# Eight-core diffusion backbone: when TensorE forms the sums of the second LayerNorm, and with how many buffers

## The chip, the cores and the metric

The kernel runs on the 8 cores of one Trainium2 chip. Each core works on its own tokens with the same weights and never speaks to the others. The metric is the device time of the slowest core, in microseconds (us). A core has five engines with a queue each: TensorE (PE, matmuls), VectorE (DVE), ScalarE (ACT), GpSimd (POOL) and SyncE (SP). They are kept in step by semaphores; an instruction that waits holds back all that is queued behind it on its engine.

## The reference, cut to what matters

```python
def _trunk_layer(x, mods, attend, w_in, w_pool, pool_scale, w_out, ln1_g, ln1_b,
                 w_up, conv_w, conv_b, w_down, ln2_g, ln2_b):
    sh1, sc1, g1, sh2, sc2, g2 = mods
    h = x * (1.0 + sc1) + sh1
    q, k, v, p = _project(h, w_in)
    attn = attend(q, k, v)
    pool = _pool_mixer(p, w_pool, pool_scale)
    mix = jnp.concatenate([attn, pool], axis=-1) @ w_out
    x = _layer_norm(DEEPNORM_ALPHA * x + g1 * mix, ln1_g, ln1_b)
    h = x * (1.0 + sc2) + sh2
    ff = _conv_ffn(h, w_up, conv_w, conv_b, w_down)      # up -> conv of width 3 -> silu(g) * a -> down
    x = _layer_norm(DEEPNORM_ALPHA * x + g2 * ff, ln2_g, ln2_b)
    return x, k, v
```

Four layers (DEPTH = 4) run one after the other. The width is 1024 and the inner width of the feed-forward part is 2816. A core has 1536 tokens: 512 of context ('P') and 1024 latent ones ('S').

## The kernel before, in words

**Layout.** `xT` (float32) and `hT` (bfloat16) hold the 1536 tokens as columns and the 1024 features as 8 chunks of 128 partitions. Tokens are treated in three blocks of 512, `tb` = 0 to 2 (block 0 is 'P', blocks 1 and 2 are 'S'). Every matmul of the parts below has 128 rows by 128 columns of weights and 512 moving columns.

**A layer** is, on TensorE, `stage_a` (query, key and value projections), `stage_b` (attention with the pooling mixer between), `proj_ln(l, 1)` (output projection and first LayerNorm), the up-projections of the feed-forward part with its first down-projection `down_a`, and `proj_ln(l, 2)` (the last eight chunks of the down-projection and second LayerNorm).

**`proj_ln`** has 24 steps `p`, `tb = p // 8`, `dc = p % 8`. On TensorE (line 670) a step is 8 matmuls into one of four PSUM banks (`HEAD_BANK`, 6, 7, 4, 5 in turn), called product `p`. VectorE adds it to `xT` (line 1087, `resid`). From the new `xT` ScalarE forms the square of the chunk in bfloat16 (line 854, tile `ysq`), and for each odd `p` GpSimd forms the sum of two neighbouring chunks (line 400, tile `ybf`). TensorE sums both over the 128 features by a matmul with a matrix of 1/1024 (`ones`): the pair sum gives the mean (line 636), the square gives the mean square (line 638). These are the norm sums of step `p` (`sums`): one matmul for even `p`, two for odd `p`. Before, they are issued ahead of product `p + 3`; there are three `ybf` and three `ysq` buffers.

**After the eight norm sums of a block** ScalarE squares the mean (line 837, `moments`, and copies it at line 839), VectorE forms the variance (line 1071), ScalarE the reciprocal root (lines 845, 847, `rstd`), VectorE (and partly GpSimd, line 408) centres and scales `xT` (lines 1105, 1115), and ScalarE writes `hT` (line 868), on which the next stage's matmuls rest.

**Last two norm sums.** Those of steps 22 and 23 are not issued in `proj_ln` but by `last_sums` inside the first tile of the next stage, ahead of its seventh matmul: in `stage_a` of the next layer (line 527) for `proj_ln(l, 2)`, in the first up-projection tile (line 689) for `proj_ln(l, 1)`. Those tiles need block 0 only. The first matmuls that need blocks 1 and 2 come later (line 499) and wait for `hT` of both.

**Ahead of `proj_ln(l, 2)`** GpSimd multiplies the two halves of the last up-projection tiles (`gate`, line 384), after a silu on ScalarE (line 909); both are queued ahead of the first square and the first pair sum. GpSimd also issues the weight DMAs (line 328) in this queue. VectorE computes the next layer's coefficients (`coef_next`, lines 949 to 954, small operations) after the residual of step 3 in layers 0 to 2.

Of the kernel before, what the change touches and what calls it, by code (L numbers as in the profile page):

```python
# [7 lines left out]
BF16 = mybir.dt.bfloat16  # L8
AF = mybir.ActivationFunctionType
ALU = mybir.AluOpType  # L10
# [18 lines left out]
MOD_AFTER = (1, 3, 5, 7, 9, 11, 13, 15, 16, 17, 19)  # L29
NP = 24  # L30
LAG_N = 12
POOL_CENT = {0: (), 1: (3,), 2: (1, 3)}
NORM_AT = {10 + i: (0, kind, j) for i, (j, kind) in enumerate((j, kind) for j in range(4) for kind in ('cent', 'mul'))}
NORM_AT.update({18 + i: (1, kind, j) for i, (j, kind) in enumerate((j, kind) for j in range(3) for kind in ('cent', 'mul'))})
# [110 lines left out]
def build_once(known):  # L145
# [23 lines left out]
    with ExitStack() as st:  # L169
# [65 lines left out]
        cur[0] = 6144  # L235
        lnm = [carve(512, F32) for _ in range(2)]
        lnq = [carve(512, F32) for _ in range(2)]
        ybf = [carve(256, BF16) for _ in range(3)]
        ysq = [carve(256, BF16) for _ in range(3)]

        S = {n: Ev(nc, st, known, n) for n in EVENTS}
        x_ld = {sg: [Ev(nc, st, known, 'x_ld_%s%d' % (sg, c)) for c in range(8)] for sg in 'PS'}
# [62 lines left out]
        def _(e):  # L305
# [88 lines left out]
            def pair_in(l, which, p):  # L394
                tb, dc = p // 8, p % 8
                cs = slice(tb * 512, (tb + 1) * 512)
                e.wait_ge(S['resid'].sem, S['resid'].at((l, which, tb, dc)))
                if p >= 7:
                    e.wait_ge(S['sums'].sem, S['sums'].at((l, which, p - 6)))
                e.tensor_tensor(out=ybf[p // 2 % 3], in0=xT[:, dc - 1, cs], in1=xT[:, dc, cs], op=ALU.add).then_inc(S['ybf'].sem, S['ybf'].did((l, which, p)))  # L400

            def centre(l, which, tb):
                e.wait_ge(S['stata'].sem, S['stata'].at((l, which, tb, 'mean')))
# [57 lines left out]
        def _(e):  # L461
            ctr = [0]

            def claim(t, bb):
                for p in banks.take(t, bb):
                    for name, event in banks.end(p):
                        e.wait_ge(S[name].sem, S[name].at(event))
# [46 lines left out]
            def stage_a(l):  # L514
                wq, wkv = v3(weights(('q', l)), 8), ring[rings.of(('kv', l))[0]][:, 0:2048].rearrange("p (a b) -> p a b", a=8)
                for step in range(len(UNITS)):
                    kind, c, sg = UNITS[step]
                    if step in (0, K_S):
                        wait_h(l - 1, 0 if l == 0 else 2, sg)
                    if step == K_P:  # L520
                        weights(('kv', l))
                    if step < K_P:
                        claim(('proj', l, step), [HEAD_BANK[step]])
                        for k in range(8):
                            if k == 6 and step == 0 and l > 0:
                                last_sums(l - 1, 2)
                            ins = e.matmul(ps[:, HEAD_BANK[step], :], wq[:, k, c * 128:(c + 1) * 128], hT[:, k, 0:512], start=k == 0, stop=k == 7)
                        ins.then_inc(S['proj'].sem, S['proj'].did((l, step)))
                        continue
                    s = SLOT_OF[step]  # L530
                    claim(('proj', l, step), [2 * s, 2 * s + 1])
                    if kind == 'q':
                        ins = feature_major(s, sg, lambda k: wq[:, k, c * 128:(c + 1) * 128], h_rhs, 8)
                    elif kind == 'k':
                        ins = feature_major(s, sg, lambda k: wkv[:, k, 0:128], h_rhs, 8)
                    elif sg == 'S':
                        o = flat(s).rearrange("p (a b) -> p a b", a=8)
                        for t in range(8):
                            for k in range(8):
                                ins = e.matmul(o[:, t, :], hT[:, k, 512 + t * 128:640 + t * 128], wkv[:, k, 128:256], start=k == 0, stop=k == 7)  # L540
                    else:
                        o = flat(s).rearrange("p (a b) -> p a b", a=4)
                        for t in range(4):
                            for k in range(8):
                                ins = e.matmul(o[:, t, :], hT[:, k, t * 128:(t + 1) * 128], wkv[:, k, 0:256], start=k == 0, stop=k == 7)
                    ins.then_inc(S['proj'].sem, S['proj'].did((l, step)))
                rings.ended(('q', l), ('proj', (l, Q_S3)))
                rings.ended(('kv', l), ('proj', (l, V_S)))
                passed[('q', l)] = passed[('kv', l)] = (l, 0, -1)
# [36 lines left out]
            def stage_b(l):  # L586
                wp = v3(ring[rings.of(('p', l))[0]], 8)
                spare = 0
                for n in range(STEPS if l == 0 else NU + LAG):
# [35 lines left out]
                    if l == 0 and n in MOD0_AT:  # L625
                        bk, spare = 6 + spare, 1 - spare
                        mod_piece(0, MOD0_AT[n], (0, 0, n), bk)

            def sums(l, which, p):
                tb, dc = p // 8, p % 8  # L630
                s0, s1 = (0, 1) if tb % 2 == 0 else (2, 3)
                if dc == 0:
                    claim(('sums', l, which, tb), [s0, s1])
                if dc % 2 == 1:
                    e.wait_ge(S['ybf'].sem, S['ybf'].at((l, which, p)))
                    e.matmul(ps[:, s0, :], ones[:], ybf[p // 2 % 3][:], start=dc == 1, stop=dc == 7)
                e.wait_ge(S['ysq'].sem, S['ysq'].at((l, which, p)))
                e.matmul(ps[:, s1, :], ones[:], ysq[p % 3][:], start=dc == 0, stop=dc == 7).then_inc(S['sums'].sem, S['sums'].did((l, which, p)))  # L638

            def last_sums(l, which):  # L640
                sums(l, which, NP - 2)
                sums(l, which, NP - 1)

            def proj_ln(l, which):
                if which == 1:
                    ws = [v3(weights(('out', l, i)), 8) for i in range(2)]
                else:
                    ws = [v3(weights(('dnb', l, i)), 8) for i in range(2)]
                for p in range(NP):
                    tb, dc = p // 8, p % 8  # L650
                    c0, bk = tb * 512, HEAD_BANK[p % 4]
                    if p >= 3:
                        sums(l, which, p - 3)
                    if dc == 0 and which == 1:
                        if l == 0:
                            e.wait_ge(S['turned'].sem, S['turned'].at((l, 4 * tb + 3)))
                        else:
                            for i in range(4):
                                e.wait_ge(S['landed%d' % i].sem, S['landed%d' % i].at((l, 4 * tb + i)))
                        e.wait_ge(S['poolT'].sem, S['poolT'].at((l, 3, 'P' if tb == 0 else 'S')))  # L660
                    elif dc == 0:
                        e.wait_ge(S['gated'].sem, S['gated'].at((l, 21, 'P' if tb == 0 else 'S')))
                    claim(('prod', l, which, tb, dc), [bk])
                    w = ws[dc // 4]
                    for k in range(8):
                        if which == 1:
                            rhs = qT[:, k, c0:c0 + 512] if k < 4 else poolT[:, k - 4, c0:c0 + 512]
                        else:
                            rhs = mT[:, k, c0:c0 + 512]
                        ins = e.matmul(ps[:, bk, :], w[:, k, (dc % 4) * 128:(dc % 4 + 1) * 128], rhs, start=k == 0, stop=k == 7)  # L670
                    ins.then_inc(S['prod'].sem, S['prod'].did((l, which, tb, dc)))
                sums(l, which, NP - 3)
                for i in range(2):
                    rings.ended((('out', 'dnb')[which - 1], l, i), ('prod', (l, which, 2, 3 + 4 * i)))
                    passed[(('out', 'dnb')[which - 1], l, i)] = (l, 1, -1) if which == 1 else (l + 1, 0, -2)

            def up(l, j, sg):
# [5 lines left out]
                if sg == 'P':  # L683
                    s = slot(('up', t))
                    for o, bk in ((0, 2 * s), (256, 2 * s + 1)):
                        for k in range(8):
                            if j == 0 and o == 0 and k == 6:
                                last_sums(l, 1)
                            ins = e.matmul(ps[:, bk, :], w[:, k, o + jj * 128:o + jj * 128 + 128], hT[:, k, 0:512], start=k == 0, stop=k == 7)  # L689
                    ins.then_inc(S['up'].sem, S['up'].did(t))  # L690
                    return
# [22 lines left out]
            for l in range(DEPTH):  # L714
# [16 lines left out]
                            nmod += 1  # L731
                proj_ln(l, 2)
                if l + 1 == DEPTH:
                    last_sums(l, 2)

        def bank(t):
            return banks.of(t)
# [2 lines left out]
        def _(e):  # L740
# [108 lines left out]
            def square_in(l, which, p):  # L849
                tb, dc = p // 8, p % 8  # L850
                e.wait_ge(S['resid'].sem, S['resid'].at((l, which, tb, dc)))
                if p >= 3:
                    e.wait_ge(S['sums'].sem, S['sums'].at((l, which, p - 3)))
                e.activation(ysq[p % 3], xT[:, dc, tb * 512:(tb + 1) * 512], AF.Square).then_inc(S['ysq'].sem, S['ysq'].did((l, which, p)))  # L854

            def out(l, which, p):

# [438 lines left out]
```

## Time and profile before

| | us |
|---|---|
| median of three runs | 2180.69 |
| the runs | 2176.21, 2180.69, 2433.82 |
| the profiled execution, its own time | 2179.07 |
| its span on the slowest core (core 1) | 2176.6 |
| spans of the 8 cores | 2167.7 to 2176.6 |

One of the three runs, that of 2433.82, was disturbed; it is not compared with anything.

Times inside the trace count from the first instruction of core 1. The engine rows give busy time and its share of the span; a matmul record lasts 0.38 us, but matmuls are pipelined and follow each other faster, so idle time in front of an instruction is counted from the modelled end of the one before.

### The profile page before, as it was taken

Reading aid. Unit: us, or ns where it says so; the run is one execution under the profiler, and the core shown is the slowest. Engines: PE = TensorE matmul, PEld = TensorE weight load, DVE = VectorE, ACT = ScalarE, POOL = GpSimd, SP = SyncE. Lnnn points to the kernel's source line nnn. Section 1 sums busy time; section 2 is a strip of 40 time slices with the busy share of each in tenths; the row PEclk is TensorE's granted clock in tenths of the full one; section 3 lists DMA queues with packets and bytes.
Section 4 is the critical chain, followed back from the end, with each engine's and each line's share of the span. In section 5 each row is a group of like instructions: output and inputs, shape, how many; then the busy total and the mean of one; then the engine's idle time right before and its main releaser. Section 6 shows DMA issues by size and latency. Waiting matters only on the chain.

```text
span 2176.6 us, 35163 instructions; the slowest of 8 cores (2167.7 to 2176.6 us)
## 1 busy us (share of the span) xinstructions
PE 2026.0 (93%) x12112; PEld 966.0 (44%) x12112; DVE 1416.7 (65%) x1723; ACT 1096.2 (50%) x1389; POOL 816.1 (37%) x741
## 2 busy tenths in 40 slices
PE   1889999999998999999999899999999899999997
PEld 0454444444444444444444444444444444444443
DVE  0475877247786787626777588743768758772677
ACT  1574744024578565304477675420447857540346
POOL 2132454114363355402454345520335435540233
PEclk9899999999999999999999999999999999999998
DMA  9891265636262045644614124464523412323303
GB/s 196 159 155 32 39 98 94 103 65 109 37 100 40 3 78 93 109 80 80 105 28 80 35 40 76 84 122 78 89 57 55 69 21 40 56 50 60 58 1 116
DMA packets 53180, 162.86 MB, mean 75 GB/s; under 512 B 25360, under 2 KB 30608, under 8 KB 38160
## 3 DMA queue, kind: packets, MB, share of 16 engines
q0 software_dynamic: 25040, 145.80, 39.1%
q1 hardware_dynamic: 27968, 14.82, 2.9%
q8 instruction: 102, 1.67, 0.3%
q14 instruction: 70, 0.57, 0.1%
HBM read 286.98 MB, written 8.39 MB: 136 GB/s over the span
## 4 chain that ended last, share of the span: by engine, by line
PE 72%; DVE 10%; issue 7%; ACT 6%; DMA 3%; POOL 2%; DVEq 0%; ACTq 0%; POOLq 0%
PE ps L499 41%; PE ps L689 11%; PE ps L670 10%; PE ps L563 2%; PE ps L611 2%; DMA ring<-w_q 2%; DVE xT L1087 2%; DVE U L1147 1%; ACT hT L868 1%; DVE xT L1105 1%; PE ps L582 1%; DMA ring<-w_dna 1%; DVE U L994 1%; PE ps L638 1%; PE ps L490 1%
## 5 line engine op out<-in xcount | busy, mean ns | idle before, releaser
L499 PE MATMUL ps<-hT,ring 128*128 128x512 bf16 x3168 | 700.7, 380 | 13.4 <-ACT hT L750 8.0
L904 ACT ACTIVATE U<-ps,vecs 128x1024 f32<-128x1024 f32 (+1 forms) x352 | 338.1, 988 | 713.7 <-PE ps L689 426.1
L384 POOL TENSOR_TENSOR U<-U 128x1024 bf16<-128x1024 f32 (+1 forms) x176 | 319.6, 1816 | 545.9 <-ACT U L909 545.3
L1147 DVE SCALAR_TENSOR_TENSOR U<-ps,vecs,U 128x1023 f32<-128x1023 f32 (+1 forms) x352 | 356.3, 1012 | 194.4 <-ACT U L904 194.3
L499 PEld LDWEIGHTS ps<-hT,ring 128*128 128x128 bf16 x3168 | 309.2, 98 | 389.4 <-issue 21.5
L1149 DVE SCALAR_TENSOR_TENSOR U<-ps,vecs,U 128x1023 f32<-128x1023 f32 (+1 forms) x352 | 357.5, 1016 | 37.4 <-DVE U L1147 0.9
L670 PE MATMUL ps<-U,ring 128*128 128x512 bf16 x1536 | 361.9, 380 | 1.3 <-issue 1.3
L689 PE MATMUL ps<-hT,ring 128*128 128x512 bf16 x1408 | 316.2, 379 | 6.2 <-DVE U L1149 3.5
L499 PE MATMUL ps<-U,ring 128*128 128x512 bf16 x1344 | 291.2, 379 | 1.8 <-DMA ring<-w_dna 1.8
L670 PEld LDWEIGHTS ps<-U,ring 128*128 128x128 bf16 x1536 | 150.3, 98 | 180.2 <-issue 4.1
L400 POOL TENSOR_TENSOR U<-xT 128x512 bf16<-128x512 f32 x96 | 122.1, 1273 | 255.2 <-DVE xT L1087 255.1
L689 PEld LDWEIGHTS ps<-hT,ring 128*128 128x128 bf16 x1408 | 135.1, 98 | 166.3 <-issue 8.4
L854 ACT ACTIVATE U<-xT 128x512 bf16<-128x512 f32 x192 | 119.6, 628 | 175.1 <-DVE xT L1087 175.1
L1163 DVE SCALAR_TENSOR_TENSOR xT<-ps,coef,xT 128x512 f32<-128x512 f32 (+1 forms) x64 | 65.1, 1017 | 217.6 <-PE ps L499 217.6
L1087 DVE SCALAR_TENSOR_TENSOR xT<-ps,coef,xT 128x512 f32<-128x512 f32 x192 | 143.1, 748 | 91.4 <-PE ps L670 88.4
L499 PEld LDWEIGHTS ps<-U,ring 128*128 128x128 bf16 x1344 | 131.1, 98 | 160.4 <-issue 3.2
L807 ACT ACTIVATE U<-ps 128x1024 bf16<-128x1024 f32 x184 | 180.6, 1025 | 14.8 <-PE ps L563 14.5
L909 ACT ACTIVATE U<-U 128x1024 f32<-128x1024 f32 (+1 forms) x176 | 147.2, 836 | 31.5 <-DVE U L1149 31.5
L392 POOL TENSOR_SCALAR xT<-xT,vecs 128x512 f32<-128x512 f32 x168 | 143.2, 855 | 19.9 <-ACT U L807 18.1
L868 ACT ACTIVATE hT<-xT,coef 128x512 bf16<-128x512 f32 x168 | 128.8, 804 | 2.1 <-DVE xT L1115 2.1
L563 PE MATMUL ps<-U,kz 128*128 128x512 bf16 x368 | 111.2, 386 | 17.5 <-ACT U L807 16.6
L372 POOL TENSOR_SCALAR_AFFINE_SELECT U<-U 128x1024 bf16<-128x1024 bf16 x56 | 76.5, 1365 | 133.1 <-ACT U L807 130.9
(92 smaller groups left out, 1584.1 us busy)
## 6 DMA issues: line engine op xcount, KB each, us to landing
ring<-w_mod POOLq DMA_DIRECT2D x48, 1024.0 KB, 10.4
ring<-w_up POOLq DMA_DIRECT2D x44, 1024.0 KB, 14.1
ring<-w_dna POOLq DMA_DIRECT2D x16, 896.0 KB, 9.9
ring<-w_out POOLq DMA_DIRECT2D x8, 1024.0 KB, 11.6
ring<-w_dnb POOLq DMA_DIRECT2D x8, 1024.0 KB, 10.2
y<-xT SPq DMA_DIRECT2D x24, 256.0 KB, 2.1
ring<-w_q POOLq DMA_DIRECT2D x4, 1024.0 KB, 11.0
xT<-x_in POOLq DMA_DIRECT2D x8, 512.0 KB, 36.6
```

Of the source, the lines that this page charges most:

```text
L384: e.tensor_tensor(out=mT[:, j % HALF, c0:c0 + n], in0=a_buf[:, 0:n], in1=g_buf[:, 0:n], op=ALU.mult).then_inc(S['gated'].sem, S['gated'].d ...
L499: ins = e.matmul(ps[:, 2 * s + h, :], lhs(k), rhs(k, c0 + h * 512, c0 + (h + 1) * 512), start=k == 0, stop=k == k_n - 1)
L563: ins = e.matmul(ps[:, 2 * s + kv, :], kz[kv][:, kb * 128:(kb + 1) * 128], qT[:, :, qb * 128:(qb + 1) * 128], start=True, stop=True)
L670: ins = e.matmul(ps[:, bk, :], w[:, k, (dc % 4) * 128:(dc % 4 + 1) * 128], rhs, start=k == 0, stop=k == 7)
L689: ins = e.matmul(ps[:, bk, :], w[:, k, o + jj * 128:o + jj * 128 + 128], hT[:, k, 0:512], start=k == 0, stop=k == 7)
L807: e.activation(PT[n % 4], flat(s), AF.Exp, scale=SCALE).then_inc(S['expd'].sem, S['expd'].did((l, n)))
L868: e.activation(hT[:, c, c0:c0 + 512], xv, AF.Identity, bias=cf(par, kB, cond, c), scale=cf(par, kA, cond, c)).then_inc(S['hA'].sem, S['hA' ...
L904: e.activation(buf[:, 0:w], src, AF.Identity, bias=vecs[:, cbc + ch:cbc + ch + 1], scale=vecs[:, cwc + ch:cwc + ch + 1]).then_inc(S['ida'] ...
L909: e.activation(g_buf[:, 0:w], g_buf[:, 0:w], AF.Silu).then_inc(S['silu'].sem, S['silu'].did((l, j, sg)))
L1087: e.scalar_tensor_tensor(out=xv, in0=ps[:, bank(('prod',) + k)[0], :], scalar=cf(l % 2, K_G1P if which == 1 else K_G2P, cond, dc), in1=xv, ...
L1147: e.scalar_tensor_tensor(out=tv[:, :, 1:L], in0=sv[:, :, 0:L - 1], scalar=vecs[:, c_0:c_0 + 1], in1=tv[:, :, 1:L], op0=ALU.mult, op1=ALU.a ...
L1149: e.scalar_tensor_tensor(out=tv[:, :, 0:L - 1], in0=sv[:, :, 1:L], scalar=vecs[:, c_2:c_2 + 1], in1=tv[:, :, 0:L - 1], op0=ALU.mult, op1=A ...
```

## The change

The norm sums of `proj_ln(l, 1)` keep their place. In `proj_ln(l, 2)` those of step 0 are issued ahead of product 5 instead of 3, those of step 1 ahead of 6, of step 2 ahead of 7, of 3 and 4 ahead of 8, of 5 and 6 ahead of 9; from step 7 on all is as before. There are four `ybf` and six `ysq` buffers, and the waits that guard their reuse are moved to match. The last norm sums are split: the two squares stay ahead of the seventh matmul of the next stage's first tile (steps 22 and 23), the last pair sum comes behind the second matmul of the tile's successor (of the tile's second half in the up-projection). The event `sums` of step 23 now fires on the pair sum and there is none for step 22.

```diff
+SUMS_AT = {1: {p + 3: [p] for p in range(NP - 3)}}
+SUMS_AT[2] = dict(SUMS_AT[1])
+SUMS_AT[2].update({3: [], 4: [], 5: [0], 6: [1], 7: [2], 8: [3, 4], 9: [5, 6]})
...
-        ybf = [carve(256, BF16) for _ in range(3)]
-        ysq = [carve(256, BF16) for _ in range(3)]
+        ybf = [carve(256, BF16) for _ in range(4)]
+        ysq = [carve(256, BF16) for _ in range(6)]
...
-                if p >= 7:
-                    e.wait_ge(S['sums'].sem, S['sums'].at((l, which, p - 6)))
+                if p >= 9:
+                    e.wait_ge(S['sums'].sem, S['sums'].at((l, which, p - 8)))
...
                             if k == 6 and step == 0 and l > 0:
-                                last_sums(l - 1, 2)
+                                last_squares(l - 1, 2)
+                            if k == 2 and step == 1 and l > 0:
+                                last_mean(l - 1, 2)
...
+            def mean_sum(which, p):
+                tb, dc = p // 8, p % 8
+                return e.matmul(ps[:, 2 * (tb % 2), :], ones[:], ybf[p // 2 % 4][:], start=dc == 1, stop=dc == 7)
+
+            def square_sum(which, p):
+                tb, dc = p // 8, p % 8
+                return e.matmul(ps[:, 2 * (tb % 2) + 1, :], ones[:], ysq[p % 6][:], start=dc == 0, stop=dc == 7)
...
-            def last_sums(l, which):
-                sums(l, which, NP - 2)
-                sums(l, which, NP - 1)
+            def last_squares(l, which):
+                for p in (NP - 2, NP - 1):
+                    e.wait_ge(S['ysq'].sem, S['ysq'].at((l, which, p)))
+                    square_sum(which, p)
+
+            def last_mean(l, which):
+                e.wait_ge(S['ybf'].sem, S['ybf'].at((l, which, NP - 1)))
+                mean_sum(which, NP - 1).then_inc(S['sums'].sem, S['sums'].did((l, which, NP - 1)))
...
-                    if p >= 3:
-                        sums(l, which, p - 3)
+                    for q in SUMS_AT[which].get(p, ()):
+                        sums(l, which, q)
...
                             if j == 0 and o == 0 and k == 6:
-                                last_sums(l, 1)
+                                last_squares(l, 1)
+                            if j == 0 and o == 256 and k == 2:
+                                last_mean(l, 1)
...
-                    last_sums(l, 2)
+                    last_squares(l, 2)
+                    last_mean(l, 2)
...
-                if p >= 3:
-                    e.wait_ge(S['sums'].sem, S['sums'].at((l, which, p - 3)))
-                e.activation(ysq[p % 3], xT[:, dc, tb * 512:(tb + 1) * 512], AF.Square).then_inc(S['ysq'].sem, S['ysq'].did((l, which, p)))
+                if p >= 6:
+                    e.wait_ge(S['sums'].sem, S['sums'].at((l, which, p - 6)))
+                e.activation(ysq[p % 6], xT[:, dc, tb * 512:(tb + 1) * 512], AF.Square).then_inc(S['ysq'].sem, S['ysq'].did((l, which, p)))
```

## Rows read from the trace of the kernel before

**Rows 1.** The page: busy time by engine, and the chain that ended last
```profile
PE 2026.0 (93%) x12112; PEld 966.0 (44%) x12112; DVE 1416.7 (65%) x1723; ACT 1096.2 (50%) x1389; POOL 816.1 (37%) x741
...
PE 72%; DVE 10%; issue 7%; ACT 6%; DMA 3%; POOL 2%; DVEq 0%; ACTq 0%; POOLq 0%
```

**Rows 2.** TensorE's waits, whole run: line, waited for, total us, times, longest
```profile
PE ps L636 <- POOL U L400: 13.1, 12, 1.9
...
PE ps L499 <- DVE U L1149: 3.6, 4, 0.9
...
PE ps L638 <- ACT U L854: 3.3, 5, 0.7
...
PE ps L499 <- ACT hT L868: 1.8, 3, 0.6
```

**Rows 3.** TensorE's timeline, second norm stage of layer 0: start us, us, line
```profile
546.27 5.34 PE L670 MATMUL ps<-U,ring 128*128 128x512 bf16 x24
552.33 0.38 PE L638 MATMUL ps<-U,ones 128*128 128x512 bf16 x1 [0.71 <-ACT U L854]
...
556.19 0.38 PE L636 MATMUL ps<-U,ones 128*128 128x512 bf16 x1 [1.76 <-POOL U L400]
...
568.92 1.89 PE L670 MATMUL ps<-U,ring 128*128 128x512 bf16 x8
```

**Rows 4.** Windows, layers 0 to 3: length, TensorE busy (matmuls), granted clock, DMA
```profile
546.27:568.92 22.65, 20.18 (x93) 1.00 0.40 76
1070.22:1092.83 22.61, 20.17 (x93) 1.00 0.39 74
1596.50:1619.15 22.65, 20.18 (x94) 1.00 0.34 66
2109.11:2131.14 22.03, 20.16 (x93) 1.00 0.00 1
```

**Rows 5.** Timelines of ScalarE, GpSimd and VectorE in the same stretch of layer 0
```profile
551.57 1.70 ACT L854 ACTIVATE U<-xT 128x512 bf16<-128x512 f32 x3
...
551.87 2.37 POOL L384 TENSOR_TENSOR U<-U 128x1024 bf16<-128x1024 f32 x1 [0.62 <-ACT U L909]
554.16 0.59 POOL L328 DMA_DIRECT2D ring<-w_p  x1
554.77 2.49 POOL L400 TENSOR_TENSOR U<-xT 128x512 bf16<-128x512 f32 x2
...
555.27 2.03 DVE L949 TENSOR_SCALAR coef<-modsT 128x8 f32<-128x8 f32 x1
...
558.69 0.75 DVE L1087 SCALAR_TENSOR_TENSOR xT<-ps,coef,xT 128x512 f32<-128x512 f32 x1
```

**Rows 6.** Timelines of TensorE and ScalarE, entry of layer 1
```profile
598.57 1.46 PE L527 MATMUL ps<-hT,ring 128*128 128x512 bf16 x6
...
600.86 0.38 PE L636 MATMUL ps<-U,ones 128*128 128x512 bf16 x1 [0.62 <-POOL U L400]
...
612.93 10.52 PE L499 MATMUL ps<-hT,ring 128*128 128x512 bf16 x48 [0.65 <-ACT hT L868]
...
599.38 0.63 ACT L854 ACTIVATE U<-xT 128x512 bf16<-128x512 f32 x1 [0.61 <-DVE xT L1087]
...
601.55 0.60 ACT L837 ACTIVATE U<-ps 128x512 f32<-128x512 f32 x1
```

**Rows 7.** TensorE's timeline, entry of layer 1's up-projections
```profile
756.93 0.38 PE L636 MATMUL ps<-U,ones 128*128 128x512 bf16 x1 [0.61 <-POOL U L400]
...
770.95 7.07 PE L499 MATMUL ps<-hT,ring 128*128 128x512 bf16 x32 [0.90 <-DVE U L1149]
```

**Rows 8.** TensorE's timeline, the last norm sums of the run
```profile
2162.74 0.38 PE L636 MATMUL ps<-U,ones 128*128 128x512 bf16 x1 [1.91 <-POOL U L400]
```

**Rows 9.** Windows in layer 2's attention, columns as in rows 4
```profile
1160.00:1163.50 3.50, 1.83 (x15) 0.99 0.86 143
1163.50:1167.00 3.50, 3.50 (x17) 0.52 0.96 152
```

More of the change, by code:

```diff
@@ L397, in pair_in @@
                 e.wait_ge(S['resid'].sem, S['resid'].at((l, which, tb, dc)))
-                if p >= 7:
-                    e.wait_ge(S['sums'].sem, S['sums'].at((l, which, p - 6)))
-                e.tensor_tensor(out=ybf[p // 2 % 3], in0=xT[:, dc - 1, cs], in1=xT[:, dc, cs], op=ALU.add).then_inc(S['ybf'].sem, S['ybf'].did((l, which, p)))
+                if p >= 9:
+                    e.wait_ge(S['sums'].sem, S['sums'].at((l, which, p - 8)))
+                e.tensor_tensor(out=ybf[p // 2 % 4], in0=xT[:, dc - 1, cs], in1=xT[:, dc, cs], op=ALU.add).then_inc(S['ybf'].sem, S['ybf'].did((l, which, p)))
             def centre(l, which, tb):
@@ L627, in stage_b @@
                         mod_piece(0, MOD0_AT[n], (0, 0, n), bk)
+            def mean_sum(which, p):
[4 more added lines that the diff above has]
+                return e.matmul(ps[:, 2 * (tb % 2) + 1, :], ones[:], ysq[p % 6][:], start=dc == 0, stop=dc == 7)
             def sums(l, which, p):
                 tb, dc = p // 8, p % 8
-                s0, s1 = (0, 1) if tb % 2 == 0 else (2, 3)
                 if dc == 0:
-                    claim(('sums', l, which, tb), [s0, s1])
+                    claim(('sums', l, which, tb), [0, 1] if tb % 2 == 0 else [2, 3])
                 if dc % 2 == 1:
                     e.wait_ge(S['ybf'].sem, S['ybf'].at((l, which, p)))
-                    e.matmul(ps[:, s0, :], ones[:], ybf[p // 2 % 3][:], start=dc == 1, stop=dc == 7)
+                    mean_sum(which, p)
                 e.wait_ge(S['ysq'].sem, S['ysq'].at((l, which, p)))
-                e.matmul(ps[:, s1, :], ones[:], ysq[p % 3][:], start=dc == 0, stop=dc == 7).then_inc(S['sums'].sem, S['sums'].did((l, which, p)))
-            def last_sums(l, which):
-                sums(l, which, NP - 2)
-                sums(l, which, NP - 1)
+                square_sum(which, p).then_inc(S['sums'].sem, S['sums'].did((l, which, p)))
+            def last_squares(l, which):
[5 more added lines that the diff above has]
+                mean_sum(which, NP - 1).then_inc(S['sums'].sem, S['sums'].did((l, which, NP - 1)))
             def proj_ln(l, which):
```

## Prediction, made before the changed kernel was run

> **What bounds the kernel now.** I read the page first: TensorE is busy for 93% of the span and carries 72% of the chain that ended last [rows 1]. So only what lets TensorE stand still, or what a stage's end waits for, is worth time. The view of TensorE's waits over the whole run comes next [rows 2]. The norm sums stand in it twice: 13.1 us in 12 waits for GpSimd's pair sum (line 636 behind line 400) and 3.3 us in 5 waits for ScalarE's square (line 638 behind line 854). Such waits are of two sorts, and TensorE's timeline tells them apart. More than half of the 16.4 us belongs to the fronts of the second norm stage, directly behind the last gates; the rest to the entries of the stages that follow, and to the end of the run.
>
> At the front of layer 0, TensorE issues 24 matmuls (products 0 to 2) from 546.27, then stands idle for 0.71 us ahead of the first square's sum and for 1.76 us ahead of the first pair sum [rows 3]. The other engines' timelines say why [rows 5]. ScalarE begins its first three squares only at 551.57, behind its last silu. GpSimd works on the last gate from 551.87 for 2.37 us, issues a weight DMA at 554.16, and starts the first two pair sums at 554.77: the first is done after 2.49 / 2 = 1.25 us, at 556.02, and TensorE starts at 556.19. Products 3 and 4 don't depend on either; they are only queued behind them. That is a pure loss of order, and TensorE has work that could go first.
>
> **The fronts, the main term.** From product 0 to the start of product 10 TensorE issues 80 product matmuls and 12 norm sums (squares of steps 0 to 7, four pair sums), 92 in all, before and after the change alike. The pace is read from the same row: products 0 to 2 are 24 matmuls in 5.34 us, of which the last is modelled at 0.38, so 23 steps take 4.96 us, 0.2157 us each. 92 x 0.2157 = 19.85 us. The windows from product 0 to product 10 are 22.65, 22.61, 22.65 and 22.03 us long in layers 0 to 3, all at full granted clock [rows 4]; the first of them ends at 568.92, where product 10 starts [rows 3]. (The last window misses a matmul's step of 0.02 us at its end; I leave it.) Lost: 2.80 + 2.76 + 2.80 + 2.18 = 10.54 us.
>
> Does the new order lose none of it? In layer 0, counted from 546.27 at that pace, with no stall: the first square's sum is due after 40 matmuls, at 554.90; its square was ready for the start at 552.33, so 2.6 us of slack. The first pair sum is due after 49 (48 product matmuls and one square's sum), at 556.84; it could start at 556.19 [rows 3]. That leaves 0.65 us, the thinnest margin of the change. In layer 3 the pair sum came 0.6 us sooner (its window is that much shorter), so the margin is wider there. The second pair sum (step 3) is due ahead of product 8, after 64 product matmuls and 4 norm sums, at 560.9; GpSimd ends it at 554.77 + 2.49 = 557.26 [rows 5]. The next item that can be late is the residual of step 4 on VectorE. It starts at 558.69, because `coef_next` stands before it with an operation of 8 columns that lasts 2.03 us, 555.27 to 557.30, which is when GpSimd's two pair sums end [rows 5]. If nothing there gets earlier, the square of step 4 is ready at 558.69 + 0.75 + 0.63 + 0.13 = 560.2 (0.63 is one square in rows 6, 0.13 the way from its end, 551.57 + 0.63, to TensorE's start at 552.33), and its sum is due after 70 matmuls, at 561.4. So 1.2 us are left, and product 8, which takes the bank of product 4, is due later still. Below this, VectorE catches up: a residual of 0.75 us against 1.73 us of product. I take the whole 10.54 us; the bounds are 0 and 10.54.
>
> The Trainium skill has a rule that speaks against this term: by "SBUF — State Buffer", section "Who interferes with whom", GpSimd shares a read and write port pair with VectorE, and of two instructions that both want it the first to start blocks the other. The 2.03 us row agrees. By it, the eight small operations, which now begin about 1.1 us sooner, could take the pair ahead of GpSimd's first pair sum and hold it back. By row: they took 558.69 - 557.30 = 1.4 us together, so from 554.2 they would end at 555.6 and the pair sum at 556.9 with its 0.14 us to TensorE at 557.0, against 556.84 due; 0.2 us a layer in three layers, by that rule 0.6 us less in all.
>
> **The entries, near nothing.** Seven entries (the up-projections of four layers, the projections of layers 1 to 3) have a wait of 0.6 us for the pair sum of step 23, 1.0 us in one. At the entry of layer 1 it is 0.62 us at 600.86 [rows 6]. The change takes TensorE past it. But what TensorE does next is bounded by something else: the first matmuls of blocks 1 and 2 start at 612.93, after 0.65 us of idleness for the `hT` that ScalarE writes (line 868), and that is the end of the chain that begins with these very norm sums (ScalarE's line 837 at 601.55, then variance, root, scaling, `hT`) [rows 6]. Three such waits stand in the list of waits, 1.8 us in all [rows 2]. In the up-projections it is the wait of 0.90 us at 770.95 for VectorE's convolution [rows 7], four of them, 3.6 us [rows 2], and VectorE is late there because the norm's tail comes first in its queue. So what TensorE gains at 600.86 it waits more at 612.93.
>
> The tail even begins a little later. Before, the pair sum starts at 600.86, the square's sum 0.22 us behind it, at 601.08. After: six matmuls from 598.57 end at 599.87, then the square of step 22; the square of step 23 is ready at 599.38 + 0.63 + 0.13 (the delay from ScalarE's end to TensorE) = 600.14, so it starts then; four more matmuls and the pair sum starts at 600.14 + 5 x 0.2157 = 601.22. It ends the norm sums 0.14 us later than 601.08 did. ScalarE goes from one operation to the next in this tail, so I take it whole: 7 x 0.14 = +1.0 us. The bounds: 0 where ScalarE or VectorE had slack, and, if the waits at the entries were worth their length, a gain of 7 x (0.62 + 0.16) + 0.4 for the long one = 5.9 us; the 0.16 is 0.38 - 0.22, the part of the last record that overlaps the next. At the run's end, TensorE has nothing to do but wait 1.91 us for the last pair sum [rows 8]; the square's sum no longer follows it, 0.2 us earlier.
>
> **Everything else** costs nothing: the same instructions, DMAs and bytes are issued on every queue, none is moved past another on SP's or GpSimd's. The six `ysq` and four `ybf` buffers remove nothing: in the old order the sums of step p - 3 are ahead of product p and the square of p is behind it, so that wait never held. In the new order three buffers would hold it; six don't.
>
> **Sum:** -10.5 + 1.0 - 0.2 = -9.7 us. The profiled execution took 2179.07 us, with 2.5 us outside its span of 2176.6; -9.7 gives 2169.4. The median of the shown runs lies 1.6 us above the profiled one.
>
> **The rivals.** (1) *The entries pay too*: the wait for `hT` and for the convolution is short of TensorE's own work, for instance since GpSimd's or ScalarE's later work is released by TensorE's earlier matmuls. For it: the waits are there in full. Against it: 612.93 is the end of a chain without TensorE in it. Then -10.5 - 5.9 - 0.2 = -16.6, 2162.4 us. (2) *The wait for the first pair sum comes back*: GpSimd's first pair sum is held back by VectorE's small operations, now sooner, or the residual of step 4 comes past 561.4. For it: 0.65 us of margin and an operation that has been seen to stand for 2 us on account of the other engine. Against it: the small operations last 1.4 us together, and delay by that much is 0.2 us of wait. If it costs the pair sum's wait again, 1.76 + 0.16 = 1.9 us in each of layers 0 to 2: 5.8 us back, 2175.2. (3) *Not faster: the clock falls at the entries.* Where TensorE had stood still often, its granted clock fell: at 1160.0 to 1163.5 it is busy for 1.83 of 3.5 us, and the next 3.5 us are granted 0.52, that is 1.2 in place of 2.4 GHz [rows 9]. A stretch like this costs half its length, 1.75 us. The idleness ahead of 612.93 and 770.95 grows from 0.65 and 0.90 to about 1.5 and 1.8 us. If the clock fell at all seven entries, 7 x 1.75 = 12.3 us are lost, 2181.7; six are the point from which it decides. Against it: idle times of 0.71 and 1.76 us within 5 us at the fronts left the granted clock at 1.00 [rows 3, 4]. The Trainium skill ("TensorE: Matmul & The Clock Gate", Part 1) says that half clock is the state of rest and activity lifts it; by that rule longer idleness at the entries can only hurt, and less at the fronts can only help; the trace agrees in rows 9.
>
> **How the numbers follow.** 2169.4 has 0.76; the entries pay 0.09 (2162.4); the pair sum's wait comes back 0.11 (2175.2); the clock 0.04 (2181.7). Runs undisturbed by anything lie between 2176.2 and 2180.7, 2 us either side of the middle, so the range is 2162 to 2177: all but the last case. A change of 2% is 43.6 us, about what a measurement of this kernel can tell from no change; every case is far inside: faster 0.01, same 0.98, slower 0.01.
>
> **What the profile after would show.** Right: TensorE's waits for the square and the pair sum at the fronts gone, the windows of rows 4 at 19.9 us each, VectorE's residual of step 4 before 560; at the entries no wait on the pair sum, but those for `hT` and the convolution longer by about 0.8 to 0.9 us each. Wrong: a wait at line 636 ahead of product 6 or at 638 ahead of product 8; fronts of over 20.5 us; waits at the entries that did not grow; granted clock under 1.00 behind one.

## The result, and the profile after

| | before | after |
|---|---|---|
| median, us (21 runs each) | 2178.20 | 2169.64 |
| median without the slow executions | 2177.43 (14 runs) | 2169.38 (17 runs) |
| profiled execution, its own time | 2179.07 | 2168.42 |
| span of its slowest core | 2176.6 (core 1) | 2166.9 (core 0) |

The ratio of the runs is 0.997, with a 95% interval of 0.996 to 0.9979: 4.6 to 8.7 us less, well inside 2%. Some executions of every kernel are slower by several per cent, with the cores of one die at a lower clock; they are left out of all ratios and of the times of the experiments.

The page after, as [rows 1]:

```profile
PE 2022.1 (93%) x12112; PEld 964.8 (45%) x12112; DVE 1421.0 (66%) x1723; ACT 1096.6 (51%) x1389; POOL 812.6 (38%) x741
...
PE 81%; DVE 7%; issue 5%; ACT 4%; DMA 2%; POOL 0%; DVEq 0%; ACTq 0%; POOLq 0%
```

TensorE's busy time is nearly the same (2026.0 and 2022.1 us); its share of the chain that ended last rose from 72% to 81%, and GpSimd's 2% went. TensorE's waits, whole run, as [rows 2]:

```profile
PE ps L587 <- DVE U L1070: 20.7, 17, 2.7
...
PE ps L502 <- DVE U L1169: 5.2, 4, 1.3
...
PE ps L502 <- ACT hT L888: 4.2, 3, 1.4
...
PE ps L640 <- ACT U L874: 2.0, 3, 1.2
...
PE ps L708 <- DVE xT L1135: 1.2, 4, 0.3
...
PE ps L636 <- POOL U L403: 0.3, 1, 0.3
```

The waits for the pair sum fell from 13.1 us to 0.3. The two waits at the entries grew, for `hT` (now line 888) from 1.8 to 4.2 us in three, for the convolution (now line 1169) from 3.6 to 5.2 us in four. The forecast of 0.8 to 0.9 us more each holds for `hT`; for the convolution it is 0.4, and another 0.3 us stands in a wait of each up-projection entry that was not there before, for VectorE's scaled `xT` (line 708). Of the 2.0 us left for squares (line 640), 1.2 are at the run's end. The first row is of the attention, and had 18.8 us with a longest of 1.4 before; it is where the prediction missed. TensorE's timeline at the front of layer 0, as [rows 3]:

```profile
546.12 8.80 PE L687 MATMUL ps<-U,ring 128*128 128x512 bf16 x40
554.75 0.38 PE L640 MATMUL ps<-U,ones 128*128 128x512 bf16 x1
554.97 1.89 PE L687 MATMUL ps<-U,ring 128*128 128x512 bf16 x8
556.69 0.38 PE L636 MATMUL ps<-U,ones 128*128 128x512 bf16 x1
```

No idle time stands in brackets: five products go first, and the pair sum is taken 10.57 us behind the stage's start, with the square's sum of step 0 one product ahead of it. The same windows, product 0 to product 10, as [rows 4]:

```profile
546.12:565.98 19.86, 19.86 (x94) 1.00 0.38 73
1068.70:1088.55 19.85, 19.85 (x93) 1.00 0.38 72
1589.09:1608.95 19.86, 19.86 (x94) 1.00 0.37 71
2101.08:2120.94 19.86, 19.86 (x94) 1.00 0.00 0
```

TensorE is busy in all of it. Less 22.65, 22.61, 22.65, 22.03 that is -2.79, -2.76, -2.79, -2.17, -10.5 us in sum. GpSimd and VectorE in that stretch, as [rows 5]:

```profile
551.71 2.36 POOL L387 TENSOR_TENSOR U<-U 128x1024 bf16<-128x1024 f32 x1 [0.62 <-ACT U L929]
554.02 0.59 POOL L331 DMA_DIRECT2D ring<-w_p  x1
554.63 2.50 POOL L403 TENSOR_TENSOR U<-xT 128x512 bf16<-128x512 f32 x2
...
554.03 0.16 DVE L969 TENSOR_SCALAR coef<-modsT 128x8 f32<-128x8 f32 x1
554.30 2.87 DVE L971 TENSOR_TENSOR coef<-coef,vecs 128x8 f32<-128x8 f32 x1
...
558.22 2.07 DVE L1107 SCALAR_TENSOR_TENSOR xT<-ps,coef,xT 128x512 f32<-128x512 f32 x3
```

VectorE's small operations did begin sooner, at 554.03. The first got through; the second stood for 2.87 us, until both pair sums had ended at 557.13. GpSimd did not wait: its pair sums begin 8.51 us behind the stage's start, 8.50 before. By "SBUF — State Buffer" of the Trainium skill ("Who interferes with whom") the engine that has the shared ports blocks the other for its whole instruction; the trace agrees, and GpSimd had them here. That the first to start gets them is not borne out by the start records: VectorE's operation began at 554.30, GpSimd's pair sum at 554.63 (in between GpSimd issued a weight DMA), and VectorE was the one that stood, for 2.84 to 2.88 us on all eight cores in layers 0 to 2. The 0.6 us that the prediction worked out by that rule were not lost. The residual of step 4 starts at 558.22, 12.1 us behind the start and so without harm.

The entries of layer 1 and of its up-projections, TensorE, as [rows 6, 7]:

```profile
595.62 1.46 PE L532 MATMUL ps<-hT,ring 128*128 128x512 bf16 x6
596.92 0.66 PE L640 MATMUL ps<-U,ones 128*128 128x512 bf16 x2
597.42 1.02 PE L532 MATMUL ps<-hT,ring 128*128 128x512 bf16 x4
598.28 0.38 PE L636 MATMUL ps<-U,ones 128*128 128x512 bf16 x1
...
610.04 1.24 PE L502 MATMUL ps<-hT,ring 128*128 128x512 bf16 x5 [1.41 <-ACT hT L888]
...
770.11 1.24 PE L502 MATMUL ps<-hT,ring 128*128 128x512 bf16 x5 [1.31 <-DVE U L1169]
```

The norm sums end with the one at 598.28, 2.66 us behind the entry; before they ended with that at 601.08, 2.51 behind it. The entry is 610.04 - 595.62 = 14.42 us long where it was 14.36 on core 1.

**By stage.** From each core's timeline I took the starts of the stages. The table gives the median over the 8 cores in us; an entry runs from the first tile to the first matmul that needs blocks 1 and 2.

| | before | after | change |
|---|---|---|---|
| second norm stage, layers 0, 1, 2 | 52.30, 51.96, 51.95 | 49.50, 49.15, 49.15 | -8.4 |
| from its start to the last matmul, layer 3 | 53.84 | 51.44 | -2.4 |
| entries of layers 1, 2, 3 | 14.36, 14.28, 14.27 | 14.42, 14.43, 14.43 | +0.4 |
| entries of the up-projections, layers 0 to 3 | 16.73, 16.30, 16.30, 16.30 | 16.89, 16.46, 16.46, 16.46 | +0.6 |
| attention (behind the entry), layer 1 | 92.85 | 93.16 | +0.3 |
| attention, layer 2 | 93.01 | 92.99 | 0.0 |
| attention, layer 3 | 93.59 | 95.40 | +1.8 |
| first norm stage, layers 1, 2, 3 | 48.87 each | 48.87 each | 0.0 |

The sum is -7.7 us. Most stages differ by hundredths from core to core; the attention differs by more, mostly where the granted clock fell. Not in the table are the start of the run up to layer 0's first norm stage (178.1 us before, 176.4 after, and 176.6 to 180.8 in the kernels below, without regard to what they change) and the rest of the feed-forward part (298.6 to 298.9 us in both, 287.5 in layer 3). The attention of layer 3 has nothing in it that the change touches.

### The profile page after: what moved, and what is told of

The parts are those of the page before. It is cut to its first block, busy times and chain, and to the rows that moved or that the text cites. A ratio compares the mean times of both kernels' runs of the same rounds, so it can differ in the third digit from the quotient of the medians.

```text
span 2166.9 us, 35131 instructions; the slowest of 8 cores (2160.9 to 2166.9 us)
## 1 busy us (share of the span) xinstructions
PE 2022.1 (93%) x12112; PEld 964.8 (45%) x12112; DVE 1421.0 (66%) x1723; ACT 1096.6 (51%) x1389; POOL 812.6 (38%) x741
## 4 chain that ended last, share of the span: by engine, by line
PE 81%; DVE 7%; issue 5%; ACT 4%; DMA 2%; POOL 0%; DVEq 0%; ACTq 0%; POOLq 0%
PE ps L502 44%; PE ps L687 14%; PE ps L708 11%; PE ps L568 2%; PE ps L616 2%; DMA ring<-w_q 2%; PE ps L640 2%; PE ps L493 1%; PE ps L587 1%; DVE U L1014 1%; PE ps L532 1%; ACT hT L888 1%; DVE U L1167 1%; ACT U L827 1%; PE ps L636 1%
```

## Experiments

All keep the computation whole. Times are medians, ratios those to the kernel before (2177.6 to 2178.6 us beside these runs). Lengths of stages are medians over the eight cores of one profiled execution each.

### One part at a time

**The fronts alone**: the new kernel with the old `last_sums`.

```diff
-                                last_squares(l - 1, 2)
-                            if k == 2 and step == 1 and l > 0:
-                                last_mean(l - 1, 2)
+                                last_sums(l - 1, 2)
...
```

> The new order at the fronts with its buffers; the last norm sums of each norm stage as in the kernel before. Theory (the fronts give all): each front, product 0 to the head of the next stage, is 2.8, 2.8, 2.8 and 2.2 us shorter than before, 10.5 us in all; the seven entries are as long as before (14.3 and 16.3 us); so about 2167.5 to 2169 where the kernel before has 2178. If the attention of layers 1 and 3, which is 0.3 and 1.8 us longer in the changed kernel, is so because of the changed entry, it is back at 92.8 and 93.6 us here; if it comes from another cause (the phase in which the stage is entered, the programs' layout), it may have any length. Rival (the entries pay too): the fronts give only part, under 6 us in all, and the run stays at 2172 or above.

Measured: 2170.84 us, ratio 0.9969 (0.9958 to 0.9981). Norm stages 49.50, 49.15, 49.15 and 51.65 at the end, 10.6 us less, entries 14.27, 14.29, 14.27 and 16.72, 16.30, 16.30, 16.30, as before but for the first, which had 14.36: the fronts give all. The attention of layers 1 and 3 is 93.13 and 95.34 us, so the entry is not what lengthened it, and by it the time is 2 us above what was expected.

**The split of the last norm sums alone**: `SUMS_AT[2]` as `SUMS_AT[1]`.

```diff
-SUMS_AT[2].update({3: [], 4: [], 5: [0], 6: [1], 7: [2], 8: [3, 4], 9: [5, 6]})
```

> The split of the last norm sums alone, with the new buffers; the order at the fronts as before. Theory: TensorE passes the pair sum but waits longer for hT and for the convolution; the norm's tail starts 0.14 us later at seven entries, 0.2 us are won at the run's end: +0.8 us, 2178 to 2180. Rival (the entries pay): 5.9 us less, about 2172.

Measured: 2181.86 us, ratio 1.0017 (1.0006 to 1.0027), slower by 1.3 to 5.9 us. Entries 14.42 and 16.46 us as in the changed kernel, run's end 53.63 in place of 53.84. The rival, that the entries pay, is out. The rest of the loss, for which the time is above the 2178 to 2180 expected, is again the attention: 93.15 and 95.28 us in layers 1 and 3, and 94.1 in layer 2, where the granted clock fell on four cores.

**The buffers alone**: both of the above undone.

> Six square buffers and four pair buffers, the order of all matmuls as in the kernel before. Theory: the waits on the buffers never held, so no difference, within 0.5 us of the kernel before, and every stage as long as there. Rival (the buffers were short): the fronts get shorter by up to 2 us each.

Measured: 2181.09 us, ratio 1.0016 (1.0005 to 1.0028), slower by 1.1 to 6.1 us. My theory missed. All norm stages and up-projections are as before, the entry of layer 1 is 0.09 us shorter (14.27), and still the attention of layers 1 and 3 takes 93.14 and 95.37 us. So the 2.1 us come with the buffers, though their waits never held.

**The last pair sum 8 matmuls later** than in the changed kernel.

```diff
-                            if k == 2 and step == 1 and l > 0:
+                            if k == 2 and step == 2 and l > 0:
                                 last_mean(l - 1, 2)
...
-                            if j == 0 and o == 256 and k == 2:
+                            if j == 1 and o == 0 and k == 2:
                                 last_mean(l, 1)
```

> The changed kernel with the last pair sum eight matmuls (1.73 us) later at each of the seven entries. Theory (the entries end with the norm's tail, which starts with this sum): every entry is 1.7 us longer than in the changed kernel, 12 us in all, about 2181. Rival (TensorE's own matmuls or another engine's work set the length of the entry): the entries stay at 14.4 and 16.5 us and the time at 2170.

Measured: 2189.06 us, ratio 1.0056 (1.0041 to 1.0071). Windows over the same two entries, changed kernel and this one:

```profile
595.62:610.04 14.42, 13.01 (x77) 1.00 0.22 37
753.65:770.11 16.46, 14.85 (x68) 1.00 0.30 53
```
```profile
598.66:614.81 16.15, 13.01 (x77) 1.00 0.19 32
759.48:777.67 18.19, 14.86 (x69) 1.00 0.29 46
```

The pair sum is 1.73 us later and each entry 1.7 to 1.9 us longer, while TensorE's busy time in it is the same: 12.5 us over seven entries. The chain that ends the entry starts with this sum. The time is 8 us above the 2181 expected, and most of that goes with the third rival of the prediction, the clock. TensorE now stands still for 3.1 us ahead of the matmuls for blocks 1 and 2, and behind it the granted clock falls:

```profile
614.81 5.52 PE L502 MATMUL ps<-hT,ring 128*128 128x512 bf16 x17 [3.14 <-ACT hT L888]
```
```profile
614.81:622.00 7.19, 7.19 (x26) 0.76 0.99 162
```

It fell behind 20 of the 24 entries of layers 1 to 3 (three on each of eight cores), where TensorE had been idle for 3.1 to 3.4 us, and inside 15 of the 32 entries of the up-projections. In the changed kernel, with 1.3 to 1.7 us of idleness, it fell at none of 56. The attention, whose length counts from the end of the entry, is 95.7, 95.0 and 97.4 us in layers 1 to 3, 2.0 to 2.6 more than in the changed kernel.

**Norm sums one product later instead of two.**

```diff
-SUMS_AT[2].update({3: [], 4: [], 5: [0], 6: [1], 7: [2], 8: [3, 4], 9: [5, 6]})
+SUMS_AT[2].update({3: [], 4: [0], 5: [1], 6: [2, 3], 7: [4]})
```

> The changed kernel with its norm sums at the fronts one product later than in the kernel before instead of two. Theory (the front's length is the wait of the first pair sum behind the gates): the pair sum is then due 1.1 us before it can start in layers 0 to 2 and 0.5 us in layer 3, so the fronts are 50.6, 50.2, 50.2 us and the last stretch 51.9, and the run 3.7 us longer than the changed kernel, 2173. Rival (any later place gives all, since the wait for the square was the one that counted): 49.5, 49.2, 49.2 us, 2170.

Measured: 2182.05 us, ratio 0.9992 (0.9947 to 1.0036): with an interval of 19 us the time tells nothing. The stages do. TensorE's timeline at layer 0 and two of the four windows:

```profile
553.00 0.38 PE L636 MATMUL ps<-U,ones 128*128 128x512 bf16 x1 [0.92 <-POOL U L403]
```
```profile
543.07:564.44 21.37, 20.35 (x94) 1.00 0.39 76
...
2101.27:2122.04 20.77, 20.35 (x94) 1.00 0.00 0
```

The norm stages are 50.58, 50.23, 50.23 and 51.91 us, as expected to 0.03. The front is what the first pair sum's wait makes it.

### Why the attention grew

The buffers' part of the change also takes waits out of two programs: three on ScalarE in each of eight norm stages (24) and one on GpSimd (8). The page counts 35,163 instructions before and 35,131 after, 32 fewer. ScalarE's timeline where the attention of layer 1 first departs, core 3, kernel before and the one with the buffers alone:

```profile
656.15 2.94 ACT L807 ACTIVATE U<-ps 128x1024 bf16<-128x1024 f32 x3
659.97 0.59 ACT L820 COPY U<-ps 128x512 f32<-128x512 f32 x1 [0.89 <-PE ps L611]
```
```profile
657.34 2.94 ACT L816 ACTIVATE U<-ps 128x1024 bf16<-128x1024 f32 x3
661.44 0.59 ACT L829 COPY U<-ps 128x512 f32<-128x512 f32 x1 [1.17 <-PE ps L613]
```

The copy starts 3.82 us after the group ahead of it, then 4.10. Its wait was done in time in both: the wait's own record stands at 51.80 and 51.79 us of the attention stage, the copy at 51.85 and 52.13. So ScalarE stood still for 0.28 us between two instructions of its own program. Counted through ScalarE's records in the trace, waits among them, such pauses have a place:

```
core 3          records of ScalarE   pause of about 0.3 us ahead of record
before          3284                 ... 827, 955, 1083, ... 1979, ... 3003, 3131
buffers alone   3260                 443, 955, 1083, 2107, 2235, 2619, 3003, 3131
record 955      before: a wait, behind which ScalarE has time to spare
                buffers alone: the copy that TensorE waits for
```

All are 59 past a multiple of 128. Of ScalarE's 26 such places, 14 show 0.32 to 0.36 us where 0.04 to 0.05 is usual, before and after alike, and no other place of the 128 shows it more than three times; at most of the others ScalarE is waiting or still at work. Of VectorE's 30, 12 or 13 show 0.39 to 0.42 us, any other place at most two. Six fewer records ahead (two norm stages at three) moved the copy onto place 955. That is tested by giving the programs their length back (the edit on ScalarE; that on GpSimd, at step 7, is alike):

```diff
...
-                if p >= 6:
-                    e.wait_ge(S['sums'].sem, S['sums'].at((l, which, p - 6)))
+                if p >= 3:
+                    e.wait_ge(S['sums'].sem, S['sums'].at((l, which, p - 6))) if p >= 6 else e.wait_ge(S['resid'].sem, S['resid'].at((l, which, tb, dc)))
```

> The changed kernel with 24 waits on ScalarE and 8 on GpSimd put back where the kernel before had its waits on the norm sums (steps 3 to 5 and step 7); they wait on the residual, which the same instruction has just waited for, so they hold nothing and only give both engines' programs the length that they had before. In the changed kernel and in the one with the buffers alone, the attention of layers 1 and 3 is 93.1 and 95.2 to 95.4 us on most cores, in the kernel before 92.9 and 93.6. Theory (the place of the programs' instructions does it, since code is loaded in pieces while the engine runs): both are back at 92.9 and 93.6 and the run is 2 us shorter than the changed kernel, about 2168. Rival (the buffers' addresses or the new order do it): 93.1 and 95.3 as there, 2170.

> The kernel with the buffers alone (order of all matmuls as before) with the same 32 waits put back. Theory (place of the instructions): equal to the kernel before in every stage, within 0.5 us. Rival (addresses of the buffers): 2 to 3.5 us slower, as the kernel with the buffers alone.

> The changed kernel with the 24 waits on ScalarE alone put back. Theory (ScalarE's program, whose copy started 0.28 us late with its wait done): attention of layers 1 and 3 at 92.9 and 93.6 us as before. Rival (GpSimd's program): 93.1 and 95.3 us.

> The changed kernel with the 8 waits on GpSimd alone put back. Theory (ScalarE's program does it): 93.1 and 95.3 us, as in the changed kernel. Rival (GpSimd's program): 92.9 and 93.6 us.

Measured: 2168.58 us, ratio 0.9951 (0.9917 to 0.9985), for the changed kernel with all 32 waits; ratio 1.0002 (0.9964 to 1.004) for the buffers alone with them; one run each with ScalarE's 24 waits, 2168.45 us, and with GpSimd's 8, 2171.25 us. The intervals are too wide for 2 us; the windows over the attention of layers 1 and 3, each on a core whose clock fell as seldom as that kernel allows, are not. Kernel before (layer 3); changed kernel; with 32 waits; with ScalarE's 24; with GpSimd's 8:

```profile
1653.99:1747.57 93.58, 80.06 (x713) 1.00 0.43 73
```

```profile
605.61:698.76 93.15, 80.07 (x712) 1.00 0.42 74
1646.75:1742.17 95.42, 80.96 (x712) 0.98 0.40 72
```
```profile
609.58:702.43 92.85, 80.06 (x712) 1.00 0.46 74
1650.25:1743.84 93.59, 80.07 (x712) 1.00 0.45 73
```
```profile
606.48:699.33 92.85, 80.06 (x713) 1.00 0.42 74
1647.41:1740.70 93.29, 80.02 (x712) 1.00 0.43 74
```
```profile
610.93:704.09 93.16, 79.17 (x702) 1.00 0.49 76
1654.27:1748.92 94.65, 78.94 (x703) 1.00 0.48 75
```

Waits that hold nothing win the time back, and ScalarE's alone do. The medians over the cores say the same for layer 3: 93.74 us with all 32, 93.55 with ScalarE's, 95.64 with GpSimd's. For layer 1 they are 92.85, 93.15 and 93.16: with ScalarE's waits four cores are at 92.85 and four at 93.4 to 95.7, with GpSimd's none is below 93.14. The buffers alone with the waits are at 92.85 and 93.59 (medians).

What 0.3 us becomes in layer 3 is seen on TensorE's timeline, kernel before, changed kernel (both core 3) and two windows behind the wait of the latter:

```profile
1731.46 0.40 PE L582 MATMUL ps<-U 128*128 128x65 bf16 x8 [0.67 <-POOL U L372]
...
1734.21 0.40 PE L582 MATMUL ps<-U 128*128 128x65 bf16 x8 [1.20 <-DVE U L1050]
```
```profile
1728.21 0.40 PE L587 MATMUL ps<-U 128*128 128x65 bf16 x8 [2.71 <-DVE U L1070]
```
```profile
1726.00:1730.00 4.00, 1.79 (x20) 0.88 0.35 72
1730.00:1733.40 3.40, 3.40 (x32) 0.64 0.00 0
```

In place of waits of 0.67 and 1.20 us stands one of 2.71. Some 6 us ahead of its end VectorE and GpSimd meet in another order: before, VectorE's operation started 0.06 us ahead of GpSimd's and lasted 1.23 us, while GpSimd's took 2.11; in the changed kernel GpSimd's started 0.21 us ahead and took 1.08, and VectorE's 1.95. Behind the wait the granted clock falls to its lower level of 1.2 GHz.

This is not read from one timeline alone. Place 2619 of ScalarE's records lies in this stage. In all seven kernels of this document whose ScalarE has 3260 records it stands ahead of an activation whose wait is done, with a pause of 0.32 to 0.34 us, and 11 us behind it comes the wait of 2.71 us: on 56 cores of 56. In all seven with 3284 records it is a wait that ScalarE reaches while still at work, and the longest wait there is 1.20 to 1.38 us: on 56 cores of 56. The two parts of the price can be told apart too. Six of the first 56 cores have the long wait and no fall of the clock in this stage; they take 94.3 to 94.7 us, 0.7 to 1.1 more than 93.6. Cores with one fall take 95.2 to 95.7, about another 1 us. How the 0.3 us at place 2619 turns the order of the two engines was not tried by itself.

### Fewer buffers, and a better version

**Three and three buffers under the new order.**

> The changed kernel's order of matmuls with three buffers for the squares and three for the pair sums, and so with all waits of the kernel before. My claim ahead of the result was that three buffers would hold up the new order. Worked out again from the places of the sums: the square of step 3 waits for the sum of step 0, at 555.3, and its own sum is due at 561.2; that of step 6 waits for the sums of step 3, ready at 562.3, due at 564.0; so theory now: nothing is held, the fronts are 49.5, 49.2, 49.2 us, and since the programs have the length of before, the attention is 92.9 and 93.6 us: about 2168, as with the 32 waits put back. Rival (the claim): the fronts are longer by 0.5 us or more each.

Measured: 2169.45 us, ratio 0.996 (0.9945 to 0.9975). Norm stages 49.50, 49.15, 49.15, end 51.44: nothing is held. The attention of layer 3 is back at 93.63. That of layer 1 has a median of 94.26: 92.85 to 92.87 us on three cores, 93.3 on one, and 95.2 or more on four. On those four the granted clock fell in it, as it does on single cores in other kernels; why on so many in this one is open.

**The last pair sum one matmul earlier**, with 32 waits put back, and then with three and three buffers.

```diff
-                            if k == 2 and step == 1 and l > 0:
+                            if k == 1 and step == 1 and l > 0:
...
-                            if j == 0 and o == 256 and k == 2:
+                            if j == 0 and o == 256 and k == 1:
```

> The kernel with the 32 waits put back, and the last pair sum one matmul earlier at each entry, behind the first matmul of the second tile. Theory (the entry ends with the chain from this sum): 0.2 us less at each of seven entries, 14.2 and 16.25 us, 1.5 us less than the kernel with the waits put back. Rival (the pair sum is not ready so early, or the entry is set elsewhere): entries of 14.4 and 16.45 us, no difference.

> The same with the last pair sum one matmul earlier at each entry. Theory: fronts and attention as with three buffers, entries 14.2 and 16.25 us, about 2167, the shortest of all and with fewer buffers than the changed kernel.

Measured: 2167.49 us, ratio 0.9937 (0.9903 to 0.9972), and 2166.18 us, ratio 0.9947 (0.9933 to 0.9961). Entries in both 14.2 to 14.3 and 16.24 us (16.66 in layer 0). The last windows:

```profile
597.46:611.76 14.30, 13.00 (x76) 1.00 0.21 37
753.46:769.70 16.24, 14.86 (x69) 1.00 0.33 48
```

Beside kernels with the same waits (14.52 us in layer 1, 14.43 in 2 and 3, 16.46) that is 0.2 us less at each. The last kernel is the fastest whose interval is narrow, 3.2 us below the changed kernel's median, and with fewer buffers.

## Why the prediction was right, and where it was not

- **The time.** 2169.4 was forecast, 2169.64 measured, in the range of 2162 to 2177; no change of 2%, as said. That it comes so near is luck. The change itself was forecast at -9.7 us; the ratio gives -4.6 to -8.7 and the stages -7.7. Two errors of opposite sign cancel: I left out 2.1 us of attention, and began at the profiled 2179.07, 0.9 us above the 2178.20 and 1.6 above the 2177.43 of the table.
- **The fronts: right.** -10.54 forecast, -10.5 measured. The pair sum was due at 556.84 - 546.27 = 10.57 behind the start and was taken at 10.57. One product later instead of two makes the front 1.08 us longer, forecast from the pace and the same release time and measured as 50.58 - 49.50.
- **The entries: right.** +1.0 forecast, +1.0 measured (0.4 + 0.6), and the chain from the last norm sum was shown by moving it both ways: 1.7 to 1.9 us for eight matmuls later, 0.2 us for one earlier. The entry of layer 1 is the exception, +0.06 where I took 0.14, and that too is the length of ScalarE's program: with the buffers alone it is 14.27 us, with the split and the old length 14.52, so the split costs 0.15 there as elsewhere and the missing waits give 0.09 back (with ScalarE's 24 waits it is 14.52, with GpSimd's 8 it is 14.43). Where the gained time went was half right: at the up-projections 0.4 us to the convolution and 0.3 to a wait for `xT` that I had not named.
- **The run's end: right.** -0.2 forecast, -0.21 with the split alone (53.84 to 53.63).
- **"Everything else costs nothing": wrong, by 2.1 us.** I wrote that the same instructions are issued on every queue. 32 waits fewer are, and that moved ScalarE's program against its own pauses. This is the step that failed.
- **"In the new order three buffers would hold it": wrong.** By the places of the sums, the square of step 6, which waits for the sums of step 3, is ready at 562.3 and its own sum due at 563.7 (81 matmuls behind 546.27); the run agrees.
- **The rivals.** That the entries pay is refuted by the split alone. The first pair sum's wait did not come back, though VectorE's operations came sooner as that rival had it. The clock did not fall at any entry of the changed kernel, with idle times of 1.31 and 1.41 us there. It did at most entries of layers 1 to 3 once the pair sum came eight matmuls later and TensorE was idle for 3.1 us, and in layer 3's attention behind a wait of 2.71 us: the mechanism was real, and the change stayed clear of it at the entries.

## What to carry to other kernels

Matmuls that only sum up another engine's late product should be queued behind work that is ready, and how far is read from two numbers: the due time in TensorE's own pace and the release time in the trace. A wait that is removed at the entry of a stage is worth nothing if the stage's end hangs on a chain that starts with the same operation; there, the place of that operation counts. And a change that adds or drops instructions on an engine should be judged stage by stage, in those stages too which it does not touch, since 24 waits less cost here a fifth of what the fronts won.

## What the runs showed that I had not expected

ScalarE pauses for about 0.3 us, and VectorE for about 0.4, between two instructions of its program at places 128 records apart (59 past a multiple of 128). About half of ScalarE's places show nothing, since it waits or works there anyway. In the changed kernel the pause cost 0.3 us in layer 1 and, by way of a longer wait and a fall of the granted clock, 1.8 us in layer 3, whose attention takes 95.2 to 96.4 us on all eight cores where it took 93.6 on six of them before. The Trainium skill ("Runtime: NRT & Kernel Launch", section "Instruction fetch mechanics") says that a program is loaded in blocks of 256 instructions while it runs, and that the crossing is mostly hidden; the trace shows a spacing of 128 records and 0.3 us, and that the pauses are the loading was not shown here.
